# A quarter of the times for the even cosines' inverse in a long convolution, with VectorE unfolding it

### Which function is being tuned?

```python
def long_conv(u, Hf, bias):
    L = u.shape[1]
    uf = u.astype(F32)
    U = jnp.fft.rfft(uf, n=2 * L, axis=1)
    y = jnp.fft.irfft(U * Hf[None], n=2 * L, axis=1)[:, :L]
    return (y + uf * bias.astype(F32)).astype(u.dtype)

def hyena_branch(proj, p):
    ...
    y = x1 * long_conv(v, Hf[:, 0], p['hy_bias'][0])
    y = x2 * long_conv(y, Hf[:, 1], p['hy_bias'][1])
    return y
```

### What does the change do?

The odd sines' inverse (8 to 11) now closes its sums in the four banks. ScalarE evicts these banks ahead of its work on spectra 4 to 7 instead of behind matrix 23. The matrices 20 to 23 are then loaded and multiplied for 256 of the 512 times only: 20 and 21 into the first half of each bank, 22 and 23 into the second, each half started anew. A new function on VectorE adds both halves of every bank onto the evicted sums, once in order and once reversed (the second half with a minus sign there), 16 operations of 256 columns a pass, ahead of the bias.

```diff
@@ -1595,7 +1595,7 @@
         ninv = ph.sb("ninv", [P, 2, CT * 2])
         bias = ph.sb("bias", [P, 2, CT])
         names = ("small", "dp", "hp", "x", "tr", "evh", "evl", "cp", "sum", "sth", "stl", "mm", "zt", "gp", "zh", "zl", "h0", "h1", "hx", "d0",
-                 "d1", "d2", "d3", "ptr", "pxp", "pfwd", "pp", "pz", "pinv", "pev", "evS", "vb", "xv", "T", "odd", "yd", "fold", "ninv")
+                 "d1", "d2", "d3", "ptr", "pxp", "pfwd", "pp", "pz", "pinv", "pev", "evS", "vb", "xv", "T", "odd", "yd", "fold", "ninv", "ec")
         S = {n: ph.sem(n) for n in names}
         s_h, s_d = (S["h0"], S["h1"]), (S["d0"], S["d1"], S["d2"], S["d3"])
         KT = (0, 2, 1, 3)
@@ -1630,7 +1630,7 @@
                         sp.wait_ge(S["mm"], NB * o + s - 3)
                     elif o:
                         sp.wait_ge(S["T"], CT)
-                    n = Q if 12 <= s < 20 else BR
+                    n = Q if 12 <= s < 24 else BR
                     for i, dst in enumerate((dh, dl)):
                         sp.dma_start(dst[:, s % 4, 0:n].bitcast(F32), tables[s, i][:, 0:n]).then_inc(s_d[s % 4], 16)
 
@@ -1733,9 +1733,11 @@
                         slot, base = 2 * (s - 28) + 1, X(o)
                     if cts[0] == 0:
                         pe.wait_ge(s_d[s % 4], 32 * (8 * o + s // 4) + 32)
+                    at = slice(Q * ((s - 20) // 2), Q * ((s - 20) // 2) + Q) if 20 <= s < 24 else slice(0, BR)
                     for t, (z, d) in enumerate(((zh, dh), (zh, dl), (zl, dh))):
                         for ct in cts:
-                            last = pe.matmul(ps[:, base + ct, :], z[:, slot, ct * P:(ct + 1) * P], d[:, s % 4, :],
+                            last = pe.matmul(ps[:, base + ct, at], z[:, slot, ct * P:(ct + 1) * P],
+                                             d[:, s % 4, 0:at.stop - at.start],
                                              start=(first and t == 0), stop=(last_one and t == 2))
                     return last
 
@@ -1761,7 +1763,7 @@
                         last = pe.matmul(ps[:, X(o) + 2 + n, :], dp[:, n], xp[:], start=True, stop=True)
                     last.then_inc(S["pfwd"], 1)
                     for s in (10, 11):
-                        back(o, s, every, False, False).then_inc(S["mm"], 1)
+                        back(o, s, every, False, s == 11).then_inc(S["mm"], 1)
                     pe.wait_ge(S["pz"], 2 * o + 2)
                     for ct in range(CT):
                         cols = slice(ct * P, (ct + 1) * P)
@@ -1770,8 +1772,9 @@
                     last.then_inc(S["pinv"], 1)
                     for p in range(4, 8):
                         forward(o, p)
+                    pe.wait_ge(S["evS"], CT * o + CT)
                     for s in range(20, 24):
-                        back(o, s, every, False, s == 23).then_inc(S["mm"], 1)
+                        back(o, s, every, s % 2 == 0, s % 2 == 1).then_inc(S["mm"], 1)
                     pe.wait_ge(S["zt"], 8 * o + 8)
                     for s in range(24, 28):
                         back(o, s, every, s == 24, False).then_inc(S["mm"], 1)
@@ -1817,13 +1820,13 @@
                         last = nc.scalar.mul(xp[:, ct * P:(ct + 1) * P], ps[:, X(o) + 1, ct * P:(ct + 1) * P],
                                              inv[:, o, 2 * ct + 1:2 * ct + 2])
                     last.then_inc(S["pev"], 1)
-                    for p in range(4, 8):
-                        spectrum_high(o, p)
-                    act.wait_ge(S["mm"], NB * o + 24)
+                    act.wait_ge(S["mm"], NB * o + 12)
                     act.wait_ge(S["stl"], 8 * o + 8)
                     for ct in range(CT):
                         nc.scalar.mul(fold[:, 0, ct, :], ps[:, Y(o) + ct, :], inv[:, o, 2 * ct:2 * ct + 1]
                                       ).then_inc(S["evS"], 1)
+                    for p in range(4, 8):
+                        spectrum_high(o, p)
 
             @block.gpsimd
             def _(pool):
@@ -1888,6 +1891,21 @@
                         slot = 2 * TILES[p] + b
                         dve.tensor_tensor(zl[:, slot, :], prod[:, p % 2, 2 * b, :], zh[:, slot, :].bitcast(F32), ALU.subtract
                                           ).then_inc(S["zl"], 1)
+
+                def unfolded(o):
+
+                    dve.wait_ge(S["mm"], NB * o + 24)
+                    dve.wait_ge(S["evS"], CT * o + CT)
+                    dve.wait_ge(S["ninv"], 1)
+                    for half in range(2):
+                        for ct in range(CT):
+                            if half:
+                                dve.wait_ge(S["ec"], 16 * o + 2 * ct + 2)
+                            gain, loss = (t[:, o, 2 * ct:2 * ct + 1] for t in (inv, ninv))
+                            part = ps[:, Y(o) + ct, half * Q:(half + 1) * Q]
+                            for out, scale in ((fold[:, 0, ct, 0:Q], gain), (fold[:, 0, ct, :Q - 1:-1], loss if half else gain)):
+                                dve.scalar_tensor_tensor(out=out, in0=part, scalar=scale, in1=out, op0=ALU.mult, op1=ALU.add
+                                                         ).then_inc(S["ec"], 1)
 
                 def prompt(o):
                     dve.wait_ge(S["pfwd"], o + 1)
@@ -1926,11 +1944,12 @@
                     multiplied(o, 7)
                     spectrum_low(o, 6)
                     spectrum_low(o, 7)
+                    unfolded(o)
                     dve.wait_ge(S["pev"], o + 1)
                     dve.wait_ge(S["x"], 16 * o + 16)
                     for ct in range(CT):
 
-                        dve.wait_ge(S["evS"], CT * o + ct + 1)
+                        dve.wait_ge(S["ec"], 16 * o + 8 + 2 * ct + 2)
                         for cols, part in ((slice(0, FOLD), fold[:, 0, ct, :]),
                                            (slice(FOLD, TS), fold[:, 0, ct, ::-1]),
                                            (slice(TS, NT), xp[:, ct * P:(ct + 1) * P])):
```

### What did one profiled run look like?

The page is one execution under the profiler, slowest core; times in us unless marked ns, Lnnn a source line. Parts: engine busy times, 40 slices in busy tenths (PEclk is TensorE's granted clock), DMA queues, the critical chain, the costliest instruction groups (busy, mean ns, idle before and its releaser), DMA issues. The chain is left out here.

```text
span 3625.7 us, 48034 instructions
## 1 busy us (share of the span) xinstructions
PE 3282.8 (91%) x18198; PEld 3057.4 (84%) x18198; DVE 1843.0 (51%) x2355; ACT 1082.4 (30%) x1714; POOL 791.9 (22%) x393
## 2 busy tenths in 40 slices
PE   2588899899999999988999899999999999889999
PEld 1366699889889999966899797988989999867999
DVE  7767342444544573268552332544543762288451
ACT  2244342434434112122211332444442112122221
POOL 3223121221221111122122231122121211122123
PEclk6688999999999999999999899999999999999999
DMA  6466634324422443366544523342423433466534
GB/s 207 151 206 195 213 131 130 117 89 122 129 87 91 153 159 133 127 227 212 181 161 145 179 100 116 117 125 92 122 93 117 156 138 139 146 224 203 178 134 171
DMA packets 222805, 536.29 MB, mean 148 GB/s; under 512 B 37748, under 2 KB 95861, under 8 KB 221206
## 3 DMA queue, kind: packets, MB, share of 16 engines
q1 hardware_dynamic: 215670, 507.95, 41.9%
q10 hardware_dynamic: 6912, 25.17, 2.6%
HBM read 397.80 MB, written 162.28 MB: 154 GB/s over the span
## 5 line engine op out<-in xcount | busy, mean ns | idle before, releaser
L2156 PE MATMUL ps<-hh,w_high 128*128 128x384 f32 x1152 | 409.3, 355 | 5.5 <-ACT attn_fout L2307 4.4
L2156 PE MATMUL ps<-hh,w_low 128*128 128x384 f32 x1152 | 390.0, 339 | 0.0
L2156 PE MATMUL ps<-hl,w_high 128*128 128x384 f32 x1152 | 388.4, 337 | 0.0
L1377 PE MATMUL ps<-hh,w_high 128*128 128x384 f32 x1344 | 310.5, 338 | 7.2 <-PEq L116 7.2
L1377 PE MATMUL ps<-hl,w_high 128*128 128x384 f32 x1344 | 306.2, 335 | 0.0
L1377 PE MATMUL ps<-hh,w_low 128*128 128x384 f32 x1344 | 306.0, 335 | 0.0
L2486 DVE TENSOR_TENSOR attn_wl<-ps,attn_wh 128x512 fp32r<-128x512 f32 (+2 forms) x200 | 117.4, 587 | 291.3 <-ACT attn_wh L2343 291.3
L2466 DVE TENSOR_REDUCE attn_nmax<-ps 128x1 f32<-128x1280 f32 x144 | 195.3, 1356 | 135.7 <-PE ps L2179 135.6
L1377 PEld LDWEIGHTS ps<-hh,w_high 128*128 128x128 f32 x1344 | 239.9, 188 | 11.7 <-POOLq L1476 7.8
L2333 ACT ACTIVATE low<-ps,attn_nmax 128x1280 f32<-128x1280 f32 x144 | 176.7, 1227 | 231.1 <-DVE attn_nmax L2466 231.1
L1377 PEld LDWEIGHTS ps<-hl,w_high 128*128 128x128 f32 x1344 | 240.7, 189 | 0.0
(11 more groups left out here) (301 smaller groups left out, 7284.6 us busy)
## 6 DMA issues: line engine op xcount, KB each, us to landing
tables<-in_dft_conv SPq DMA_DIRECT2D x64, 512.0 KB, 4.2
gates<-attn_fout SPq DMA_DIRECT2D x144, 192.0 KB, 3.2
branch_gate<-gates SPq DMA_DIRECT2D x48, 576.0 KB, 4.0
w_raw<-in_w_mg ACTq DMA_DIRECT2D x48, 512.0 KB, 4.0
mixin_grow<-in_w_ada SPq DMA_DIRECT2D x48, 512.0 KB, 3.6
conv_dh<-tables SPq DMA_DIRECT2D x96, 256.0 KB, 2.9
conv_dl<-tables SPq DMA_DIRECT2D x96, 256.0 KB, 3.5
aux<-qk SPq DMA_DIRECT2D x64, 288.0 KB, 6.3
```

The source lines that it names most:

```text
L1377: last = pe.matmul(dst, w[:, b, k, :], x[:, k, cols], start=(k == 0 and n == 0), stop=(k == KD - 1 and n == 2))
L2156: last = pe.matmul(ps[:, X_BANK, 0:CH], w[:, j % 2, k, :], x[:, k, (c % 3) * CH:(c % 3 + 1) * CH], start=(k == 0 and n == 0), stop=(k == K ...
```

### How long did it take before?

| | |
|---|---|
| time, median of 3 | 3632.62 us |
| span of the profiled execution | 3625.7 us |
| TensorE matmuls busy | 3282.8 us (91%) |
| VectorE busy | 1843.0 us (51%) |
| ScalarE busy | 1082.4 us (30%) |
| GpSimd busy | 791.9 us (22%) |
| mean granted TensorE clock | 0.955 |

### What did the forecast say?

VectorE's additions, 6.3 us a pass against 5.6 us idle, were to end each pass about 1.5 us later. Four passes gave 6 us, plus about a quarter of 5 us for TensorE's clock: 3640 us, range 3632 to 3648.

### What happened to the run time?

The kernel needs nearly the same time, 0.2% more.

The kernel after the change took 3636.52 us, median of 12 runs (3633.96 to 3640.58); the kernel before took 3630.93 us beside it. The ratio is 1.002, interval 1.0012 to 1.0029: slower by about 7 us (4.4 to 10.5). The profiled execution took 3635.39 us, its span is 3633.7 us against 3625.7.

The account below looks back on a forecast made before the run.

Parts of the forecast that it names:

- within 0.2%: Whole kernel: the changed time stays within 0.2% of the kernel before; chance 0.44.
- slower: Whole kernel: the changed kernel is slower than before, beyond the 0.2% band; chance 0.49.
- a pace of 0.39 to 0.40 us for 256 columns: VectorE's 16 new additions in each pass: 0.39 to 0.40 us each back to back, 6.3 us a pass.
- the 1.4 us of the fourth quarter matrix (23): TensorE, each pass: of about 5.4 us saved only this counts; the fourth matrix ends near 3328.8 instead of 3330.19.
- ScalarE's moved eviction: ScalarE, each pass: the earlier eviction fits an idle gap and costs nothing.
- about 1.5 us later: End of each pass: additions from 3328.8 to 3335.1, gating until 3347.1 instead of 3345.53; four passes, 6 us.
- a half clock: TensorE's new waits may slow its clock: fourth matrix up to 1.4 us later, 5 us over four passes, a quarter taken.

### Why was the prediction right?

The prediction was slightly slower, 3640 us in a range of 3632 to 3648; measured were 3636.52 us, 0.2% over the kernel before (0.12 to 0.29%). That lies on the border between its cases "within 0.2%" (chance 0.44) and "slower" (0.49).

**The main cause: VectorE's new additions lie on the path, and TensorE's saved matmuls hardly do.** With the additions left out, the changed kernel took 3630.15 us, level with before (ratio 0.9993, interval 0.9984 to 1.0002); with each addition made twice it took 3662.77 us, 26 us more than the changed kernel, where the extra additions themselves take 25 us.

**What the additions cost.** Forecast was a pace of 0.39 to 0.40 us for 256 columns, worked out between 0.746 us of 512 columns and 0.346 us of 128, 6.3 us a pass. The trace has 6.27 us a pass (1732.80 to 1739.07 in the second), 0.392 us each. The forecast's own figures give a little more: 0.48 us for one, less the 0.07 us by which two of 512 columns overlap, is 0.41, or 6.5 us. The Trainium skill (VectorE: DVE Perf Modes, "The TRN2 errata — SBUF-src ops pay a fixed extra latency per instruction") gives an operation that reads PSUM 120 cycles and, without a faster mode, one per element at 0.96 GHz; for 256 elements that is an estimate of 0.392 us, and the trace agrees with it as the pace, while a single one lasts 0.476 us.

**What TensorE's halving gave.** The prediction said that of 5.4 us a pass only the 1.4 us of the fourth quarter matrix (23) count, since the third and fourth wait for VectorE's splits. After the change TensorE waited 2.3 to 2.5 us ahead of the third and 1.0 to 1.7 us ahead of the fourth in all passes. With the additions left out and TensorE kept busy with repeated products, VectorE's first odd sums came 1.1 to 1.9 us earlier than before and no more: in these passes that is all the path the halved matmuls had. ScalarE's moved eviction cost nothing, as forecast: its next cast started 2.06 us after VectorE's last product of the fifth spectrum in every pass, before and after.

**The idle time that had to take the additions.** VectorE idled 5.6 us a pass before, in two pieces: 3.1 ahead of the bias, 2.5 ahead of the first odd sums. The prediction let the additions start when the fourth matrix is done, 0.9 us after the last split, and so put the first odd sums, behind additions and 12.0 us of gating, about 1.5 us later. In the pass with TensorE's full clock the additions start 0.97 us after the last split. That much stays idle, and 6.27 us go into the 4.6 that are left: the first odd sums came 1.7 us later (24.15 against 22.43 us after the last splits began), and the pass ended 1.4 us later. All 16 additions wait for the fourth matrix, though the sums of the first half are closed with the second; starting these 8 in the idle time behind the splits was not tried.

**The clock.** The prediction feared that TensorE's new waits would bring back a half clock, at most 1.4 us a pass, and took a quarter of 5 us for it. In the profile it came in three passes of four: the fourth quarter matrix ran at a granted clock of 0.50 instead of 1.00, and the additions began 1.24 us later (7.08 against 5.84 us after the last splits began). This term was mis-sized for that execution, 3.7 us instead of 1.2. Over the three profiles with such waits (the changed kernel, without its additions, with them twice) it came in 5 of 12 passes, in the two with the waits filled by repeated products in none of 8. With the waits filled but the additions left in, the kernel took 3633.67 us, still 0.14% over before (0.05 to 0.23%): the clock is the smaller part, 3.7 us by the rows of the profiled execution and about 2 by the times, which alone don't prove its size.

**What was luck.** The mechanism was right, the nearness of the sum in part luck. The forecast added 6 us for the additions and 1.2 for the clock to 3632.62 us; beside the changed kernel, the kernel before took 3630.93. In the profiled executions the passes grew by 9.0 us behind the splits, a little more than the forecast's 7, and by about 3 us ahead of them, which the forecast didn't have; the rest of the kernel was about 4 us shorter.

**What is open.** With the additions left out and TensorE kept busy, the passes show 5 us less than before behind the splits, but the median was level (3630.41 us, ratio 0.9999, 0.999 to 1.0008). In the profile of that kernel 3.7 us of the gain went into the stretch ahead of the splits (63.1 us against 59.3), where TensorE's clock fell to half in all four passes, before in three. The stretch took 13.5 to 14.2 us in passes at the full clock and 14.9 to 16.7 in the others; whether the change makes the others more frequent was not tried.

### What carries over to other kernels?

Halving an engine's work pays only where that engine ends the wait; here it stood waiting for the splits either way, and the halves came back as idle time. Before moving work to a half-idle engine, add up its idle time between the moment when the moved work can start and the next thing that waits for it: 6.3 us did not fit into 5.6, of which 1 us came too early, though VectorE was busy only 51% of the span. Not tried here: to put such additions where the engine still waits earlier in the stage, or to fold them into operations it makes anyway.

### What did the runs show of the hardware that was not expected?

TensorE's granted clock fell to half after waits as short as these: in the first pass after the change, 2.50 us of wait, about 1.1 us of matmuls at the full pace (0.12 us each of 256 columns), then half the pace (0.21 us each) for the rest of the third quarter matrix and, behind a second wait of 1.24 us, for the fourth. A like pair of waits, 2.50 and 1.67 us, in the profile without the additions left it at the full level. In the stretch ahead of the splits, too, the length of a wait does not tell the cases apart: over six profiles the waits for the next products were 2.38 to 2.97 us in the 7 passes that kept the full clock, 2.33 to 3.92 us in the 17 in which it fell. The Trainium skill (TensorE: Matmul & The Clock Gate, "Part 1: The HAM clock gate (the "warmup" mystery)") has the same two levels, 1.2 and 2.4 GHz, and says that activity releases the throttle; the rows of 0.50 and 1.00 agree with the levels.
